# Expert weights in 1 MB halves with 8 KB runs, in place of 2 MB pieces with 16 KB runs

## The edit

Every 2 MB piece is now loaded by two transfers of 1 MB, one for each half of the buffer's free dimension, so the run per partition is 8 KB. The first half raises the buffer's old semaphore, the second half one that earlier stages used (`w_loaded`, `page_loaded`, `rows_loaded`), with that one's earlier count added. TensorE waits for each half ahead of the matmuls that read it, and gives each half free after them; SP reloads each half when it is free. The order of the matmuls is the same.

```diff
-        piece_free = sem("piece_free")
+        half_free = sem("half_free")
...
+        second_loaded = w_loaded + page_loaded + rows_loaded
+        SECOND_FROM = [32, 96, 96, 384, 384, 256, 512, 288]
...
+            def load_half(slot, e, j, second):
+
+                if j < 4:
+                    src = ins["w_gu"][0, bass.ds(e, 1), 2 * j * P:(2 * j + 2) * P, :].rearrange("o (p a) n -> (o p) a n", p=P)
+                    src, dst = src[:, second:second + 1, :], ring_gu[slot][:, second:second + 1, :]
+                else:
+                    src = ins["w_dn"][0, bass.ds(e, 1), 4 * (j - 4) * P:4 * (j - 3) * P, :].rearrange("o (p a) n -> (o p) a n", p=P)
+                    src, dst = src[:, 2 * second:2 * second + 2, :], ring_dn[slot][:, 2 * second:2 * second + 2, :]
+                sp.dma_start(dst, src).then_inc((piece_loaded, second_loaded)[second][slot], 16)
+
             def load_piece(slot, e, j):
 
-                if j < 4:
-                    src, dst = ins["w_gu"][0, bass.ds(e, 1), 2 * j * P:(2 * j + 2) * P, :], ring_gu[slot]
-                else:
-                    src, dst = ins["w_dn"][0, bass.ds(e, 1), 4 * (j - 4) * P:4 * (j - 3) * P, :], ring_dn[slot]
-                sp.dma_start(dst, src.rearrange("o (p a) n -> (o p) a n", p=P)).then_inc(piece_loaded[slot], 16)
+                for second in range(2):
+                    load_half(slot, e, j, second)
...
                     e, j = n // PIECES, n % PIECES
-                    sp.wait_ge(piece_free, group * (4 * PIECES) + (n - NSLOT + 1 + PIECES))
-                    load_piece(n % NSLOT, expert_at(e), j)
+                    for second in range(2):
+                        sp.wait_ge(half_free, group * (8 * PIECES) + (2 * (n - NSLOT + PIECES) + 1 + second))
+                        load_half(n % NSLOT, expert_at(e), j, second)
...
-                def piece(j):
+                def half_piece(j, second):
 
                     n = PIECES * q + j
                     slot = n % NSLOT
-                    pe.wait_ge(piece_loaded[slot], group * 48 + (16 * (n // NSLOT + 1) + (16 if slot < 4 else 0)))
+                    before = SECOND_FROM[slot] if second else 16 if slot < 4 else 0
+                    pe.wait_ge((piece_loaded, second_loaded)[second][slot], group * 48 + (16 * (n // NSLOT + 1) + before))
                     return slot
...
                 for k in range(KD):
-                    if k % 2 == 0:
-                        slot = piece(k // 2)
+                    slot = half_piece(k // 2, k % 2)
...
-                    if k % 2:
-                        last.then_inc(piece_free, 1)
+                    last.then_inc(half_free, 1)
...
                 for k in range(KD):
-                    if k % 4 == 0:
-                        slot = piece(4 + k // 4)
+                    if k % 2 == 0:
+                        slot = half_piece(4 + k // 4, k % 4 // 2)
...
-                    if k % 4 == 3:
-                        last.then_inc(piece_free, 1)
+                    if k % 2:
+                        last.then_inc(half_free, 1)
```

More of the change, by code:

```diff
@@ L426, in trunk_kernel @@
         gscratch, so_copied = sem("gscratch"), sem("so_copied")
-        forerun = {"pe": [(s_, 1) for s_ in (pg_turned, act_turned)] + [(piece_free, PIECES)],
+        second_loaded = w_loaded + page_loaded + rows_loaded
+        SECOND_FROM = [32, 96, 96, 384, 384, 256, 512, 288]
+        forerun = {"pe": [(s_, 1) for s_ in (pg_turned, act_turned)] + [(half_free, 2 * PIECES)],
                    "act": [(s_, 1) for s_ in (sg_ready, act_copied)],
@@ L656, in _ @@
             load_group(group, lambda n: NE - 4 + n, last=True)
-            sp.wait_ge(piece_free, group * (4 * PIECES) + (2 * NSLOT + 1 + PIECES))
+            sp.wait_ge(half_free, group * (8 * PIECES) + 2 * (2 * NSLOT + 1 + PIECES))
             for n, name in enumerate(("ln2_g", "ln2_b")):
@@ L1635, in expert @@
                 act.wait_ge(act_turned, i + 2)
-                act.wait_ge(piece_free, i * PIECES + PIECES)
+                act.wait_ge(half_free, i * (2 * PIECES) + 2 * PIECES)
                 act.activation(act_T, psum[4][:, :].rearrange("p (c n) -> p c n", c=4), ACT.Copy).then_inc(act_copied, 1)
                 take_turned(i + 1)
-                act.wait_ge(piece_free, i * PIECES + 2 * PIECES)
+                act.wait_ge(half_free, i * (2 * PIECES) + 4 * PIECES)
                 act.wait_ge(comb_done, i * 3 + 3)
```

## The program it belongs to

```
def expert_block(xb, e):                       # xb: rows of one expert, width 1024
    h = xb @ w_gu[e] + b_gu[e]                 # w_gu[e]: 1024 x 2048 (8 MB)
    gt = jnp.minimum(h[:, :D_FF], SWIGLU_LIMIT)
    up = jnp.clip(h[:, D_FF:], -SWIGLU_LIMIT, SWIGLU_LIMIT)
    return ((up + 1.0) * (gt * jax.nn.sigmoid(SWIGLU_ALPHA * gt))) @ w_dn[e] + b_dn[e]   # w_dn[e]: 1024 x 1024 (4 MB)
...
y[tok] += gate * expert_block(h[tok], e)       # for the top 4 experts e of each token
out = layernorm(alpha * h + y)
```

## Where the time went without the edit

| | |
|---|---|
| time, median of three | 1411.1 us |
| profiled execution: time, span | 1411.72 us, 1410.0 us |
| TensorE busy (matmuls) | 1375.9 us, 98% of the span |
| DMA in most slices of the expert stage | nine tenths or more busy, 427 to 429 GB/s |
| chain that ended last | PE 82%, DMA 15%, VectorE 2%, ScalarE 1% |
| in it, waits on DMA `big<-in_w_gu` | 14% of the span |
| `w_gu` matmuls from `big` (L1294) | 1536, 338.0 us, 594 ns each |
| TensorE idle before them, for DMA `big<-in_w_gu` | 5.3 us |
| 2 MB piece of `w_gu` into `big`, issue to landing | 25.0 us |

### Its profile

One profiled execution on the slowest core, in us unless ns is written; L12 is line 12 of the kernel. 1 busy time (PEld: TensorE's weight loads), 2 busy tenths in 40 slices (PEclk: granted clock), 3 DMA queues, 4 the chain that ended last, 5 costly groups with the idle time before them and its releaser, 6 DMA issues.

```text
span 1410.0 us, 20556 instructions
## 1 busy us (share of the span) xinstructions
PE 1375.9 (98%) x7829; PEld 656.1 (47%) x7829; DVE 440.2 (31%) x946; ACT 296.8 (21%) x507; POOL 93.6 (7%) x122
## 2 busy tenths in 40 slices
PE   9999999999999999999999999999999999999996
PEld 6667999766775433333333333333333333333332
DVE  0355774763335311131112211221122111221115
ACT  1125531342211311121112111111111111111111
POOL 0031400203000000000000000000000000000000
PEclk9999999999999999999999999999999999999998
DMA  8831340729785899999999999999999999999992
GB/s 293 287 104 57 109 165 25 209 80 294 210 336 207 338 413 428 427 429 428 429 427 429 429 428 429 428 428 429 428 429 429 428 429 428 429 429 428 429 428 112
DMA packets 77473, 476.62 MB, mean 338 GB/s; under 512 B 9490, under 2 KB 37458, under 8 KB 52658
## 3 DMA queue, kind: packets, MB, share of 16 engines
q1 hardware_dynamic: 73184, 464.85, 81.2%
q0 software_dynamic: 2288, 9.51, 2.0%
q10 hardware_dynamic: 1954, 1.63, 0.4%
HBM read 471.54 MB, written 8.59 MB: 341 GB/s over the span
## 4 chain that ended last, share of the span: by engine, by line
PE 82%; DMA 15%; DVE 2%; ACT 1%; issue 0%; SPq 0%
PE bank L1294 24%; DMA big<-in_w_gu 14%; PE bank L1327 13%; PE bank L992 4%; PE bank L1266 4%; PE bank L1245 4%; PE bank L754 3%; PE bank L738 2%; PE bank L1161 2%; PE bank L809 2%; PE bank L811 2%; PE bank L817 2%; PE bank L1174 2%; PE bank L1238 2%; PE bank L1256 1%; PE bank L1316 1%
## 5 line engine op out<-in xcount | busy, mean ns | idle before, releaser
L1294 PE MATMUL bank<-big,gates 128*64 128x512 f32 x1536 | 338.0, 594 | 5.8 <-DMA big<-in_w_gu 5.3
L1294 PEld LDWEIGHTS bank<-big,gates 128*64 128x64 f32 x1536 | 107.9, 137 | 217.6 <-issue 203.0
L1327 PE MATMUL bank<-big,gates 128*64 128x512 f32 x768 | 170.1, 595 | 0.0
L2377 DVE TENSOR_SCALAR gates<-bank 128x512 f32<-128x512 f32 x32 | 22.1, 692 | 437.1 <-PE bank L1307 437.1
L1633 ACT ACTIVATE gates<-gates 128x512 f32<-128x512 f32 x32 | 20.1, 630 | 454.8 <-DVE gates L2377 454.8
L1327 PEld LDWEIGHTS bank<-big,gates 128*64 128x64 f32 x768 | 53.0, 137 | 114.1 <-issue 114.1
L1707 POOL TENSOR_TENSOR gates<-gates,nsaT 128x192 f32<-128x192 f32 x64 | 31.4, 513 | 982.6 <-PE bank L1337 863.1
L2400 DVE TENSOR_TENSOR work<-work,bank 128x512 f32<-128x512 f32 x128 | 82.0, 682 | 42.6 <-PE bank L1266 42.6
L2396 DVE TENSOR_TENSOR work<-work,bank 128x256 f32<-128x256 f32 x32 | 13.5, 421 | 202.2 <-PE bank L1269 202.2
L1266 PE MATMUL bank<-gates 64*128 64x512 f32 x260 | 73.4, 641 | 0.9 <-ACT gates L1643 0.9
L1641 ACT ACTIVATE gates<-bank 128x512 f32<-128x512 f32 x32 | 19.1, 597 | 258.4 <-PE bank L1269 258.4
(11 more groups left out here) (387 smaller groups left out, 1620.1 us busy)
## 6 DMA issues: line engine op xcount, KB each, us to landing
big<-in_w_gu SPq DMA_DIRECT2D x96, 2048.0 KB, 25.0
big<-in_w_dn SPq DMA_DIRECT2D x48, 2048.0 KB, 28.3
front_rows<-in_w_gu SPq DMA_DIRECT2D x16, 2048.0 KB, 24.3
front_cols<-in_w_gu SPq DMA_DIRECT2D x16, 2048.0 KB, 25.7
front_rows<-in_w_dn SPq DMA_DIRECT2D x8, 2048.0 KB, 29.5
front_cols<-in_w_dn SPq DMA_DIRECT2D x8, 2048.0 KB, 31.0
big<-in_w_in SPq DMA_DIRECT2D x5, 2048.0 KB, 8.4
big<-in_cache_cmp_kv SPq DMA_DIRECT2D x64, 128.0 KB, 2.6
```

The lines of the kernel that those rows point to most:

```text
L1294: last = pe.matmul(psum[2 + n][half * CAP:(half + 1) * CAP, :], xe[:, k % 4, (k // 4) * CAP:(k // 4 + 1) * CAP], ring_gu[slot][:, k % 2, c ...
L1327: last = pe.matmul(psum[5][half * CAP:(half + 1) * CAP, :], act_T[:, k % 4, (k // 4) * CAP:(k // 4 + 1) * CAP], ring_dn[slot][:, k % 4, ha ...
```

## Expected

The prediction took the DMA queue to pace the expert stage: -3.6 us from an earlier start and shorter end, +11 us from a lower rate, net +7.4 us. It expected 1418.5 us, range 1406.5 to 1424.

## Timing with the edit

Run time went up by 0.76%.

The changed kernel takes 1422.51 us (1421.48 to 1423.19, four runs) against 1410.7 us before: a ratio of 1.0076, 95% interval 1.0063 to 1.009. By that ratio it is slower by 10.7 us; the medians differ by 11.8 us. The profiled executions show a little less: spans of 1419.1 and 1410.0 us.

A forecast was written before the change was run, and what follows sets the result against it.

The forecast's parts named there:

- The DMA queue paces the expert stage: Expert stage: an expert's 12.58 MB take 29.4 us at 428 GB/s, 64 of its matmuls 13.95 us; TensorE catches up late.
- Runs of 8 KB move about 423 GB/s, a straight line between the 4 KB runs of `w_o` and the 16 KB runs of the experts: Expert weight loads: about 159 ns per 4 KB and 612 ns per 16 KB on one engine give 310 ns for 8 KB.
- The stream grows by 11 us: Expert stage: the 184 pieces (386 MB) after the preloaded eight take 912.5 us at 423 GB/s, not 902 us at 428.
- Twice as many transfers may add a little: Expert weight loads: the doubled number of transfers may add a little time; no size was given.
- The end is shorter by 1.8 us: End of expert stage: TensorE has 8 matmuls left after the last w_gu landing, not 16, half of 3.65 us.
- The stream starts 1.8 us earlier: Start of expert stage: the first buffer comes free after 8 matmuls, not 16, so reloads may start some 1.8 us earlier.
- The other side, 8 KB runs at 428 GB/s and 1407.5 us: Expert loads: w_o's rate came from scattered rows, not run length, so only the two gains stay; faster had chance 0.24.

## Afterwards

### Why the prediction was right in direction and range, and which sizes were off

The main cause of the slowdown is the shorter contiguous run for each partition, in a stage that the DMA engines pace: the weights arrived at 422 GB/s, not 428. With one transfer per piece and only the runs cut from 16 to 8 KB, the kernel took 1424.36 us (ratio 1.0087 to before); with two transfers per piece and runs of 16 KB it took 1411.31 us (0.9997).

- *The DMA queue paces the expert stage.* Right for the end of the stage, but by a thin margin: the 13.95 us that were set beside 29.4 us of loads are the `w_gu` matmuls alone, and a whole expert takes TensorE 28.42 us (rows below). The engines' share is 1.01 for hundreds of microseconds before and after, and 1.4% less rate (428 to 422 GB/s) alone, with whole pieces in 8 KB runs, became 12.1 us more from the first reload to the last landing of `w_gu`.
- *Runs of 8 KB move about 423 GB/s, a straight line between the 4 KB runs of `w_o` and the 16 KB runs of the experts.* Right within 1 GB/s. Worked out from the rates, one of 16 engines takes 612.5 ns for a run of 16 KB at 428 GB/s, 310.6 ns for 8 KB at 422 and 159.8 ns for 4 KB at 410: each additional run costs about 9 ns (2 x 310.6 - 612.5 = 8.7; 2 x 159.8 - 310.6 = 9.0). The Trainium skill's page "DMA: Bandwidth & Descriptors", section "Specifications", gives 512 B as the smallest transfer at line rate; read as a rule that nothing above it costs, this case differs, since 8 KB and 4 KB runs moved 422 and 410 GB/s where 16 KB moved 428. The Trainium skill's same page, section "Why small descriptors are slow (HBM only)", has a fixed overhead of about three cycles per packet beside one cycle for every 32 bytes. With a fixed cost per packet the trace agrees in kind, but not in size: by that overhead alone the rate would fall by some 0.6% from 16 KB to 8 KB, an estimate from that page, and it fell by 1.4%.
- *The stream grows by 11 us.* Somewhat small: 12.1 us where only the runs were shortened, since the estimated rate stood 1 GB/s high. With the halves it grew by 13.3 us; the other 1.2 us belongs to the early start, below.
- *Twice as many transfers may add a little.* They add nothing that can be measured: 1411.31 us against 1411.76 us, with 3,073 more packets under 512 B. The Trainium skill's same page, section "Anatomy of one DMA — SWDGE (gpsimd) path", calls the semaphore write of a transfer essentially free on this chip; these loads come from the sync queue, and they agree.
- *The end is shorter by 1.8 us.* Right: 1.94 us of `w_gu` matmuls after the last landing, not 3.65 us.
- *The stream starts 1.8 us earlier.* The term that was mis-sized. The first reload is indeed issued 1.7 us earlier, counted from the first expert's start. But from that start to the end the two kernels that load halves in 8 KB runs took 948.8 and 948.9 us, and the one that loads whole pieces in 8 KB runs took 950.9 us: 2.0 to 2.1 us less for the halves, of which 1.7 us is the shorter end. The early start was worth some 0.4 us.
- *The other side, 8 KB runs at 428 GB/s and 1407.5 us.* Ruled out: neither source pattern that was tried restored the rate. With each half read from one contiguous megabyte the kernel took 1422.8 us.

The margin, in the chain of the kernel before, by the starts of the `w_dn` matmuls of four experts:

```profile
491.49 7.02 PE bank L1327 x32
...
917.74 7.02 PE bank L1327 x32
...
1147.38 7.02 PE bank L1327 x32
...
1382.30 7.02 PE bank L1327 x32
```

The first two are 15 experts apart, 28.42 us for each: TensorE works through the lead of eight preloaded pieces, and the chain holds no DMA there. The last two are eight experts apart, 29.37 us for each: there TensorE waits for the loads.

Part of what the early start lost shows in the first 30 us after the first expert's start, here with whole pieces in 8 KB runs and then after the change:

```profile
471.93:501.93 30.00, 30.00 (x155) 10.25 (x157) 5.83 (x11) 5.66 (x8) 0.98 (x2) 1.00 0.84 332
```

```profile
470.34:500.34 30.00, 30.00 (x155) 10.40 (x157) 5.73 (x11) 5.61 (x8) 0.98 (x2) 1.00 0.90 347
```

The last two numbers are the share of the DMA engines and the GB/s. The halves are ahead by 15 GB/s for 30 us, 0.45 MB, an estimated 1.1 us at 422 GB/s and not 1.7 us. In both kernels the engines are not yet full here, so the queue does not pace the stage from its first microsecond. Why a part is lost, and where the rest goes, stays open: no run tested the start alone, and these are single executions.

Net: 7.4 us forecast, 10.7 us measured. In the profiled executions, from the first expert's start to the end, the change cost 948.8 - 938.9 = 9.9 us: 12.0 us for the shorter runs alone, less 0.4 us for the start and 1.7 us for the end. Against the forecast some 1 us of the difference lies in the rate and some 1.4 us in the start; the 0.8 us left to 10.7 us lie within its interval, 8.9 to 12.7 us.

### What to carry to other kernels

Where a stage is paced by full DMA engines, price a finer split by the length of its runs: halving 16 KB runs cost 1.4% of the rate, 12 us of this kernel, against some 2 us gained by finer waits. Count runs and transfers apart: splitting each transfer in two cost nothing in a full queue here as long as the runs stayed whole (by partitions, though a matmul over all partitions must then wait for both). The loss per run could be estimated from two rates that the trace already had, both from stretches with a full DMA share: 423 GB/s for 8 KB runs, and 422 were measured. The 412 to 414 GB/s that an earlier load had shown with 4 KB runs were less exact: the experts' weights in 4 KB runs moved 410, and the kernel took 1453.03 us where 1446 had been expected.

### What had not been expected

The sync queue (SP) is held in some of its issues when the runs get shorter. These rows of one line's instructions give the minimum, median and maximum time of an issue of `w_dn` into `big` in ns: first the kernel before, then that with two transfers of 16 KB runs, then the changed kernel.

```profile
L616 SPq DMA_DIRECT2D big<-in_w_dn x48: 327/333/1377, 391.6 to 1317.1; - x48
```

```profile
L618 SPq DMA_DIRECT2D big<-in_w_dn x96: 472/475/1415, 391.2 to 1316.7; - x96
```

```profile
L621 SPq DMA_DIRECT2D big<-in_w_dn x96: 332/1929/6237, 391.3 to 1337.1; - x96
```

At the median such an issue took 0.33 us in the kernel before, 0.48 us with two transfers of 16 KB runs, and 1.93 us after the change, up to 6.2 us. Not every issue is held: those of `w_gu` into `big` have a median of 0.47 us after the change, though they too reach 6.2 us. With 4 KB runs a transfer of `w_gu` landed 18 us after its issue, against 26 us with 8 KB runs in transfers of the same size, so SP did not run as far ahead. A queue that holds a fixed number of runs would be an explanation, but these figures do not bear it out: 26 us at 422 GB/s are an estimated 11 MB or 1,340 runs of 8 KB under way, and 18 us at 410 GB/s are 7.4 MB or 1,800 runs of 4 KB. What limits SP stays open. The chain that ended last after the change shows the hold as SP's:

```profile
PE 69%; DMA 18%; SPq 9%; DVE 2%; ACT 1%; issue 1%
```

This 9% does not look like a second cause. The DMA share is 1.01 in each stretch of 200 us from 500 to 1300 us, so SP waits for a queue that is full. With one transfer per piece and 8 KB runs SP has only 4% of the chain, the rate is the same 422 GB/s, and the time, 1424.36 us, is no better.
